# The next tile's norm and rotation ahead of the fourth head's row minimum, in the last head group

## The diff under test

In a step whose next tile is of group C itself (six of eight steps in each of two layers: not the step that projects two tiles, and not the last), `nmul` and `rope` of the next tile stand after the third head's exponential and ahead of the fourth head's row minimum. Before, they stood after the first value product. For other groups the order is as it was (`late` does nothing for group C). `nmul` and `rope` have work on VectorE and GpSimd only.

```diff
@@ -355,11 +355,14 @@
         o.extend([("sc", g, t, 2), ("sm", g, t, 2)])
         if nx:
             norms(*nx, 0)
-        o.extend([("tp", g, t, 1), ("ex", g, t, 2), ("sm", g, t, 3), ("ex", g, t, 3)])
+        o.extend([("tp", g, t, 1), ("ex", g, t, 2)])
+        if nx and g == C:
+            norms(*nx, 1)
+        o.extend([("sm", g, t, 3), ("ex", g, t, 3)])
         if nx:
             project(*nx, 1)
         o.append(("pv", g, t, 0))
-        if nx:
+        if nx and g != C:
             norms(*nx, 1)
             late(*nx)
         o.append(("tp", g, t, 2))
```

## What the kernel has to compute

```python
z = split_columns(rms_norm(x, w['g_in']) @ w['w_in'])
...
c_q = rotary(rms_norm(split_heads(z['c_q'], N_HEADS), g[2]), q_pos, ROT_DIM)
c_k = rotary(rms_norm(z['c_k'], g[3])[:, :, None], q_pos, ROT_DIM)[:, :, 0]
c_v = z['c_v']
k_sel = min(DSA_TOPK, (P + T) // 4)
y_c = indexed_sparse_attention(c_q, split_heads(z['c_iq'], IDX_HEADS), z['c_iw'], q_pos,
                               cat(pc_k, c_k), cat(pc_v, c_v), cat(pc_ik, c_ik), k_pos, k_sel)
```

```python
top_val, top_idx = lax.top_k(score, k_sel)
...
s = jnp.einsum('bqhd,bqkd->bhqk', qb, kg).astype(jnp.float32) * HEAD_DIM ** -0.5
p = masked_softmax(s, jnp.isfinite(top_val)[:, None])
return jnp.einsum('bhqk,bqkd->bqhd', p.astype(v.dtype), vg)
```

## The kernel as it stood

| what | value |
|---|---|
| time, median of 3 | 3038.35 us (3038.28 to 3040.16) |
| the profiled execution's own time | 3047.14 us |
| span of the profiled execution | 3045.4 us |
| TensorE matmul busy | 2591.4 us, 85% |
| VectorE busy | 1610.8 us, 53% |
| ScalarE busy | 1092.0 us, 36% |
| GpSimd busy | 460.0 us, 15% |
| mean granted TensorE clock | 0.932 of full |
| group C's steps in the first layer | about 904 to 1058 us of the span |

### Profiler output for the unedited kernel

One profiled execution on the slowest core, in us unless ns is written; L12 is line 12 of the kernel. 1 busy time (PEld: TensorE's weight loads), 2 busy tenths in 40 slices (PEclk: granted clock), 3 DMA queues, 4 the chain that ended last, 5 costly groups with the idle time before them and its releaser, 6 DMA issues. The chain is left out here.

```text
span 3045.4 us, 34968 instructions
## 1 busy us (share of the span) xinstructions
PE 2591.4 (85%) x11330; PEld 1483.4 (49%) x11330; DVE 1610.8 (53%) x3420; ACT 1092.0 (36%) x2781; POOL 460.0 (15%) x955
## 2 busy tenths in 40 slices
PE   6788788898889798999866887888888897989998
PEld 3344455565555544444333444555655665444443
DVE  2467586765666522352125675767656665223521
ACT  3334345544544422111133343445445444221111
POOL 1210222120011012110012101221200110121100
PEclk9899999999999998899978999989999998988999
DMA  5001000100011241112050010001000112411120
GB/s 174 3 8 43 26 6 9 62 12 15 15 46 46 80 147 53 44 60 87 21 167 3 11 40 26 8 8 62 11 15 16 46 45 78 142 59 44 60 87 21
DMA packets 106637, 145.22 MB, mean 48 GB/s; under 512 B 27608, under 2 KB 85848, under 8 KB 104152
## 3 DMA queue, kind: packets, MB, share of 16 engines
q1 hardware_dynamic: 106456, 142.99, 14.3%
HBM read 113.81 MB, written 28.23 MB: 47 GB/s over the span
## 5 line engine op out<-in xcount | busy, mean ns | idle before, releaser
L1062 PE MATMUL pj<-w_buf,xn_t 128*128 128x512 f32 (+5 forms) x2880 | 972.7, 491 | 35.9 <-ACT sq L1253 10.3
L1062 PEld LDWEIGHTS pj<-w_buf,xn_t 128*128 128x128 f32 x2880 | 546.0, 194 | 390.8 <-issue 267.5
L1435 DVE MAX8 top<-acc 128x8 f32<-128x512 f32 (+5 forms) x384 | 343.6, 895 | 13.2
L1438 DVE MATCH_REPLACE8 acc<-top,acc 128x512 f32<-128x512 f32 (+5 forms) x384 | 336.3, 876 | 0.0
L1833 PE MATMUL sc<-xn_t,mi_t 128*128 128x512 f32 x576 | 281.4, 636 | 3.5 <-DVE kt L2159 1.8
L1050 PE MATMUL tb<-ident,probs 128*128 128x128 f32 x1104 | 176.5, 285 | 121.9 <-ACT idxs L1384 40.3
L1833 PE MATMUL sc<-w_buf,xn_t 128*128 128x512 f32 x576 | 258.2, 594 | 0.0
L1396 ACT ACTIVATE probs<-probs,nmx 128x640 f32<-128x640 f32 (+7 forms) x256 | 193.3, 755 | 159.7 <-DVE nmx L1567 145.2
L1050 PEld LDWEIGHTS tb<-ident,probs 128*128 128x128 f32 x1104 | 126.7, 143 | 183.7 <-issue 106.0
L1221 ACT ACTIVATE z<-pj 128x512 f32<-128x512 f32 (+2 forms) x180 | 74.2, 412 | 382.2 <-issue 203.0
L1084 PE MATMUL sc<-kt,qt 64*128 64x512 f32 (+7 forms) x768 | 204.0, 544 | 7.8 <-ACT kt L1221 7.7
(11 more groups left out here) (271 smaller groups left out, 2890.6 us busy)
## 6 DMA issues: line engine op xcount, KB each, us to landing
w_buf<-in_w_in SPq DMA_DIRECT2D x18, 1024.0 KB, 9.0
mix_scratch<-mixt SPq DMA_DIRECT2D x64, 128.0 KB, 1.8
ct<-in_a_past SPq DMA_DIRECT2D x8, 1024.0 KB, 5.5
kt<-mix_scratch SPq DMA_DIRECT2D x16, 512.0 KB, 4.1
xn_t<-in_w_out SPq DMA_DIRECT2D x2, 4096.0 KB, 14.0
w_buf<-in_w_gate SPq DMA_DIRECT2D x4, 2048.0 KB, 10.8
ct<-in_d_past SPq DMA_DIRECT2D x8, 1024.0 KB, 4.8
out_xs<-xi_more SPq DMA_DIRECT2D x12, 512.0 KB, 2.9
```

Of the source, the lines that this page charges most:

```text
L1062: m = nc.tensor.matmul(pj[:, 0:n], xn_t[:, k, t * P:(t + 1) * P], w[:, k, col:col + n], start=k == 0, stop=k == KC - 1)
L1435: link(dve.max(top8[:, :], x))
L1438: link(dve.match_replace(x, top8[:, :], x, TAKEN))
```

## Expected

TensorE was taken to bound the last head group. Shorter waits for the rotation were to give 4 us a layer, 8 in two, and the clock 1 us more, for 3029.5 us, range 3022 to 3037.

## Timing with the edit

| what | before | after |
|---|---|---|
| time, median | 3039.26 us (3038.28 to 3040.16, 4 runs) | 3019.74 us (3017.17 to 3020.49, 4 runs) |
| the profiled execution's own time | 3047.14 us | 3020.49 us |
| span of the profiled execution | 3045.4 us | 3018.7 us |

The account below looks back on a forecast made before the run.

Parts of the forecast that it names:

- Where the time was lost before: TensorE, last head group: waits for the next tile's rotated q and k, five times a layer, 9.8 us together; removed.
- The price of the later minimum: Fourth head's minimum starts 1.1 us later, and with it its exponential, ScalarE's copies and the turn at 1010.61.
- The share of the wait that stays as gain: Step 5 keeps some 0.9 of 2.23 us, four tenths; same share of 9.8 gives 4 us a layer, 8 in two.
- the sum had allowed 1.1: Step 5: fourth head's turn starts near 1011.7, takes 0.84; after its first copy, q and k turn near 1012.8.
- The clock: the step that failed: TensorE's clock fell after step 4's 2.4 us wait; shorter pauses give back 1 us likeliest, up to 5.
- The strongest way to be slower: ScalarE's chain behind the minimum ends last in all twelve steps, each losing up to 1.1 us: 3050 us; slower 0.05.

## Afterwards

### Why the prediction was right in its direction and wrong in its size

The kernel took 19.5 us less, and the main cause was TensorE's clock: in group C's steps the same matmuls took 12.6 us less (261.5 to 248.9 us busy, at a granted clock of 0.97 against 0.94 and 0.91), and the pauses between them 5.2 us less. The prediction had it the other way round, 8 us from the pauses and 1 us from the clock.

**Where the time was lost before.** It was said that in group C's steps (one for each tile, numbered from 0) TensorE waits for the rotated q and k of the next tile before it can turn (transpose) them, 9.8 us in five places of the first layer, and that an earlier norm removes this wait. Right: in the changed kernel no wait for the rotation is left in either layer. The range, 3022 to 3037 us, still missed the 3019.74 us that were measured, since the gain, 19.5 us, was over twice the forecast 8.9 (3038.35 less 3029.5).

**The price of the later minimum.** It was put at 1.1 us, the length of the three norm operations, passed on by ScalarE to the fourth head's turn. Right: in step 5 the minimum stood 1.1 us behind the norm's start, and that turn's wait grew from 0.62 to 1.66 us.

**The share of the wait that stays as gain.** It was put at four tenths, 4 us a layer. Too high: TensorE's idle time in group C's steps fell by 5.2 us in the two layers together, not 8. After the fourth head's turn the q and k turn waited for a bank that ScalarE had to copy out first. It started 1.46 us after the fourth head's turn began (1002.91 to 1004.37), where the sum had allowed 1.1, so step 5 won 0.57 us of its 2.23 and not 0.9. The trace of before had this interval one turn earlier: 1.50 us from the third head's turn (1009.11) to the fourth's. Taking the share from step 5 alone was also too kind to step 2, where the norm had already followed the minimum without a selection round between them: its pause was 1.18 us before and 0.32 and 0.87 after.

**The clock: the step that failed.** The prediction gave the shorter pauses 1 us of clock, and 5 at most, with no sum behind either number. This term was the main cause of the measured outcome: 12.6 of the 17.8 us that the traces show in group C. In the kernel before, TensorE paused for 1.53 to 2.40 us ahead of the q and k turn in steps 1, 4, 5 and 6 of each layer. Seven of these eight pauses were followed by a fall of the clock to its lower level: the value product of step 4 took 2.40 us and not 1.31, the scores behind it 2.72 and not 1.56, and over six microseconds the granted clock was 0.53. In the changed kernel the fall stays out in seven of these eight places, all but step 6 of the first layer. Without bringing any q and k turn forward, ten left-over turns of the identity in those eight pauses took the kernel from 3039.2 to 3026.7 us, and five left-over products in their place to 3027.4. With the turns, matmul busy time of group C, the added work left out, fell from 261.5 to 247.2 us at an unchanged sum of waits and filling (50.4 and 50.8 us). So the clock's part is shown by itself and not only argued.

The rows for this term were in the trace of before. The prediction named one pair, a product at 2.40 us beside its twin at 1.31, and did not make the sum; that pause alone had 2.6 us of excess behind it, with the turn and the scores. The excess of the slow matmuls over equal ones at full clock is 1.5 to 2.8 us behind each of the seven pauses, 14.6 us together, and 1.6 us of it is left in the changed kernel. An eighth fall, behind a pause of 2.4 us at the start of step 7 in the second layer, which the change does not touch, cost 1.4 us before and 1.6 after. Together 16.1 us became 3.2: an estimate from these rows, 12.8 us, that comes near the 12.6. What could not be read from the trace of before is whether a pause cut in two (1.7 and 0.7 us in steps 4 to 6) would keep the clock up. In five places of six it did; in step 1 the pause just became shorter (0.9 and 0.7 us), and the clock stayed up in both layers.

The Trainium skill, page "TensorE: Matmul & The Clock Gate", section "HAM oscillation — how this bites in real kernels", says that a wait in which the array idles can throw it back to half rate, so that the next piece of work starts slow, and that this is paid each time. By that rule, the trace agrees in kind: seven of eight pauses had matmuls of up to twice their time behind them, though not the eighth. The waits of that section's case are longer; here 1.5 to 2.4 us were enough. The same page, section "Part 4: PE-mode transpose", says that transposes do not count as busy time in the same way for the clock. Ten such turns in each pause nevertheless held the clock as five products did (0.98 and 0.99 granted in the group's stretches), so here the measurement decides. Whether turns alone would raise a clock that has fallen was not run.

**The strongest way to be slower.** It was that ScalarE's chain behind the minimum already ends last in all twelve steps, at up to 1.1 us each, for 3050 us (twelve times 1.1 on 3038.35 is 3051.6). It does end last once the rotation is early, but the wait for the rotation had been longer still in steps 1, 4, 5 and 6, and in no step did TensorE's pauses grow by more than 0.02 us. What this chain costs was measured: with norm and rotation right behind the minimum, and still ahead of the selection round, the kernel took 3013.5 us, 7.2 less than the changed one, with the same busy time of TensorE in group C (248.6 us) and 7.0 us less idle time of TensorE. The late norm came from the selection round, 2.5 us long, that stood between the minimum and the norm in steps 1, 4, 5 and 6. The minimum did not have to make way.

**Outside group C** no change is shown. The rest of the span was 2724.5 us in the changed kernel's profile, 2725.5 in its second, and 2723 to 2727 with the norm behind the minimum, with the added turns and with the added products. The profile of the kernel before shows 2733.4, but that execution took 8 us more than the median of its kernel.

### What to carry to other kernels

Where TensorE pauses for a microsecond or two, compare the matmuls behind the pause with equal ones elsewhere, and add their excess to the price of the wait, for every such pause. Here the excess that went away was over twice the idle time that the change won. Removing one fall does not settle the next pause: with the norm behind the minimum, slow matmuls appeared behind step 7's pause in both layers, where the kernel before had them in one. When an operation is wanted earlier, move it past what delays it and no further: behind the minimum it was early enough, and ahead of it it held up the chain that ends last.

### What the runs showed of the hardware that was not expected

- Behind eight pauses of 1.5 to 2.4 us the clock fell in seven cases, and the slow matmuls lasted some 3 to 6 us. After a pause of 2.23 us in step 5 it stayed out in the first layer (value product 1.53 us) and came after 2.22 us in the second (2.83 us), with the same work around it.
- The pause of 2.39 us at the start of step 7 stands in every kernel, in each layer. Of its twelve cases in six profiles, six had slow matmuls behind them: in the second layer of the kernel before and of both profiles of the changed one, in both layers with the norm behind the minimum, in the first layer with the added turns, in none with the added products.
- Two pauses of 1.66 to 1.72 and 0.62 to 0.73 us with a turn of 0.74 to 0.85 us between them did not bring it down in steps 4 and 5. Two of 1.59 and 0.49 us in step 6 did in the first layer (value product 3.26 us for 1.75, in both profiles) and not in the second.
- Work whose result nobody reads made the kernel 12.5 us faster, since it kept TensorE busy in pauses in which it would have stood still. Taking the pauses away by the order of the work was worth more (25.6 us with the norm behind the minimum).
